# A one-core transformer block (two attention branches, 32 experts): attention work in another order, and an out-projection in plain float32

### Which function is being tuned?

```python
h = rms_norm(x, attn_norm_g)                       # x: 256 tokens x 1024, float32
qa, ka, va, qb, kb, vb, gate_pre = split(h @ w_in) # w_in: 1024 x 6400
ya = diff_attention(...)        # 8 heads, each softmax1 - lam * softmax2, then a norm
yb = swa_attention(...)         # 16 heads in a window, a sink per head
g  = sigmoid(gate_pre).reshape(256, 2, 1024)
mix = g[:, 0] * ya + g[:, 1] * yb
x = x + mix @ w_out             # 1024 x 1024
x = x + moe_ffn(rms_norm(x, ffn_norm_g))  # top 4 of 32 experts, 1024 -> 2048 -> 1024
```

### What was edited?

- `ScalarE`: half a weight split per slot, after the exponentials of the item, where both halves came ahead of them every second slot. The bias line is made in slot 1 rather than at the start.
- Gate units come in the order 2, 0, 1, 3 (before 2, 3, 1, 0), and the mix's transposes go in three groups of blocks, (0 to 3), (4, 5), (6, 7), of which the first two need neither the last unit nor the last items.
- The out-projection reads unsplit float32 weights and an unsplit float32 mix: 8 products where there were 24, in the order (0,0), (1,0), (0,1), (1,1) of (t, d), with the first router half inside the last of them. Ring buffers 4 and 5 are free once the projection is over.
- Small loads go from GpSimd's and ScalarE's queues to SyncE's, and GpSimd makes its constants ahead of the first norm.

```diff
--- before.py
...
+++ after.py
...
 ORDER = [("q_b", 0), ("kv_b", 0), ("q_a", 0), ("k_a", 0), ("v_a", 0), ("q_b", 1),
-         ("q_a", 1), ("k_a", 1), ("v_a", 1), ("gate", 2), ("gate", 3), ("gate", 1), ("gate", 0)]
+         ("q_a", 1), ("k_a", 1), ("v_a", 1), ("gate", 2), ("gate", 0), ("gate", 1), ("gate", 3)]
...
 B_SPLIT = {1: (0, 1), 2: (2, 3), 3: (4,), 4: (5,), 5: (6,)}
-EARLY_BLOCKS, LATE_BLOCKS = (0, 1, 6, 7), (2, 3, 4, 5)
-MIX_BLOCKS = (EARLY_BLOCKS, LATE_BLOCKS)
+MIX_BLOCKS = ((0, 1, 2, 3), (4, 5), (6, 7))
...
 
 def last_dense_use(buf):
 
-    return max(g for g in range(N_DENSE) if buf in (dense_buf(g), hi_buf(g)))
+    return max(g for g in range(N_DENSE) if buf == dense_buf(g) or g < N_IN and buf == hi_buf(g))
 
 
 def first_col(c):
...
         TR = [bank[3:5], bank[5:7]]
-        OUT = [bank[0:2], [bank[2], bank[0]]]
-        LG = [bank[1], bank[7]]
+        OUT = [[bank[0], bank[2]], [bank[1], bank[0]]]
+        LG = [bank[7], bank[1]]
...
 
+        def mix_bank(t, g):
+
+            return (TR[t][0], TR[t][1], (O, QT)[t])[g][:, 0:P * len(MIX_BLOCKS[g])]
+
...
             sp.dma_start(g1_rows[:, :], attn_g.rearrange("a (k p) -> (a k) p", p=P)).then_inc(g1_in, 16)
+
+            def bcast(src, n):
+                return bass.AP(src.tensor, src.offset, [[0, P], [1, n]])
+
+            def small_loads():
+
+                for i, v in enumerate((lq1, lk1, lq2, lk2)):
+                    sp.dma_start(lamv[:, i, :], bcast(v, HD)).then_inc(lam_in, 16)
+                sp.dma_start(rw[:, :, :].rearrange("p (j r) n -> p j (r n)", r=2),
+                             router_w[0].rearrange("(j p r) n -> p j (r n)", p=P, r=2)).then_inc(misc_in, 16)
...
+                    for n in range(3):
+                        sp.dma_start(b_rest[NE * n:NE * (n + 1), :], b_gu[0]).then_inc(bgu_in, 16)
+                if g == DENSE_RING - 1:
+                    small_loads()
 
             def load(n, src):
                 dst = ring[:, n % RING, :, :].rearrange("p k n -> p (k n)").rearrange("p (k n) -> p k n", k=src.shape[1])
...
 
-            for m in sorted(range(RING), key=last_dense_use):
+            free_first = sorted(range(RING), key=last_dense_use)
+            for m in free_first:
                 if last_dense_use(m) < N_IN:
                     sp.wait_ge(proj_mm, TT * (last_dense_use(m) + 1))
                 else:
-                    sp.wait_ge(out_mm, N_OUT + last_dense_use(m) - N_IN + 1)
+                    sp.wait_ge(out_mm, TT * (last_dense_use(m) - N_IN + 1))
                 load(m, job_chunk(0, m))
-                if m == 0:
+                if m == free_first[1]:
                     sp.wait_ge(proj_mm, N_UNITS)
                     for t in range(TT):
                         sp.dma_start(xres[:, t, :], x[0, t * P:(t + 1) * P, :]).then_inc(x_again[t], 16)
                     load_extra(1, 1)
-                if m == 1:
+                if m == free_first[3]:
                     sp.wait_ge(mixT_mm, 3)
                     sp.wait_ge(mix_ready, 1 + TT)
                     load_extra(0, 0)
...
-
-            pool.wait_ge(first_in[1], 16)
-            for r in range(3):
-                pool.dma_start(b_rest[NE * r:NE * (r + 1), :], b_gu[0]).then_inc(bgu_in, 16)
-            pool.dma_start(rw[:, :, :].rearrange("p (j r) n -> p j (r n)", r=2),
-                           router_w[0].rearrange("(j p r) n -> p j (r n)", p=P, r=2)).then_inc(misc_in, 16)
-            pool.dma_start(sink[:, :], bcast(sinks, NH_SWA)).then_inc(misc_in, 16)
-            pool.dma_start(rb[:, :], bcast(router_b, NE)).then_inc(misc_in, 16)
...
-            act.wait_ge(line_mm, 1)
-            nc.scalar.activation(pT[0:NBUCKET, 0, 1, :], bank[7][0:NBUCKET, 0:LINE], ACT.Copy).then_inc(line_sb, 1)
-            act.wait_ge(line_sb, 1)
-
-            act.dma_start(bias_line, pT[0:NBUCKET, 0, 1, :]).then_inc(line_out, 16)
 
             def split_hi(c, halves=(0, 1)):
 
...
@@ -594,6 +596,14 @@
             for t in range(TT):
                 act.wait_ge(x_in[t], 16)
                 nc.scalar.activation(yb[:, t, :], h[:, t, :], ACT.Square, accum_out=ssx[:, t:t + 1]).then_inc(xsq, 1)
+            split_hi(1, (0,))
+
+            def store_line():
+
+                act.wait_ge(line_mm, 1)
+                nc.scalar.activation(pT[0:NBUCKET, 0, 1, :], bank[5][0:NBUCKET, 0:LINE], ACT.Copy).then_inc(line_sb, 1)
...
@@ -689,22 +699,20 @@
 
             def mixT_out(n):
 
-                t, g = (n, 0) if n < TT else (n - TT, 1)
+                t, g = divmod(n, MIX_GROUPS)
+                k0, k1 = MIX_BLOCKS[g][0], MIX_BLOCKS[g][-1] + 1
                 act.wait_ge(mixT_mm, n + 1)
-                for i in range(2):
-                    k0 = MIX_BLOCKS[g][2 * i]
-                    last = nc.scalar.activation(mixT_hi[:, k0:k0 + 2, t * P:(t + 1) * P],
-                                                TR[t][g][:, 2 * i * P:2 * (i + 1) * P].rearrange("p (b s) -> p b s", b=2),
-                                                ACT.Copy)
-                last.then_inc(mixT_hi_ready, 1)
+                nc.scalar.activation(mixT[:, k0:k1, t * P:(t + 1) * P],
+                                     mix_bank(t, g).rearrange("p (b s) -> p b s", b=k1 - k0),
+                                     ACT.Copy).then_inc(mixT_ready, 1)
 
             for s in range(N_SLOTS):
                 if s == N_UNITS - 1:
-                    for n in range(TT):
+                    for n in range(MIX_GROUPS - 1):
                         mixT_out(n)
                 unit_out(s)
-                if s % TT == 0:
-                    split_hi(s // TT + 1)
+                if s == 1:
+                    store_line()
                 if is_normed(s - 1):
                     qk_out(s - 1)
                 if s - T_LAG in ITEM_AT:
@@ -716,22 +724,26 @@
                     item_exp(s - FIRST_ITEM_SLOT)
                 if ITEM_AT.get(s - PV_LAG, ITEMS) < NH_DIFF:
                     item_out_squares(s - PV_LAG - FIRST_ITEM_SLOT)
+                c, b = divmod(s + 3, 2)
+                if c < N_IN:
+                    split_hi(c, (b,))
                 for n in B_SPLIT.get(s, ()):
                     if n not in (1, 3):
                         split_bias_act(n)
 
-            mixT_out(TT)
-            split_hi(N_DENSE - 1)
-            mixT_out(TT + 1)
+            mixT_out(MIX_GROUPS - 1)
+            mixT_out(MIX_GROUPS)
+            mixT_out(MIX_GROUPS + 1)
+            mixT_out(MIX_GROUPS + 2)
 
             def x1_square(t, d):
-                act.wait_ge(x1_ready, N_OUT * t + d + 1)
+                act.wait_ge(x1_ready, TT * d + t + 1)
                 xs = slice(d * CH, (d + 1) * CH)
                 nc.scalar.activation(h2[:, t, xs], xres[:, t, xs], ACT.Square,
                                      accum_out=ssh[:, t, d:d + 1]).then_inc(x1sq, 1)
 
...
                     item_scores(s - FIRST_ITEM_SLOT)
-                if s // TT + 1 < N_DENSE - 1:
+                if s // TT + 1 < N_IN:
                     split_lo(s // TT + 1, (s % TT,))
...
                                                 ALU.subtract).then_inc(b_split, 1)
-                if s == N_UNITS - 5:
+                if s == N_UNITS - 6:
                     gated(slice(0, q), va[:, :, 0:q], unit_of("kv_b", 0) + 1, ITEM_ORDER.index(1) + 1)
                     gated(slice(D + q, D + 3 * q), yb[:, :, q:3 * q], unit_of("gate", 2) + 1, ITEM_ORDER.index(13) + 1)
                 if s == N_UNITS - 3:
-                    gated(slice(D + 3 * q, 2 * D), yb[:, :, 3 * q:D], unit_of("gate", 3) + 1, ITEM_ORDER.index(15) + 1)
+                    gated(slice(q, 3 * q), va[:, :, q:3 * q], unit_of("gate", 0) + 1, ITEM_ORDER.index(5) + 1)
+                    mixed(q, 3 * q, 3)
                 if s == N_UNITS - 2:
                     gated(slice(D, D + q), yb[:, :, 0:q], unit_of("gate", 1) + 1, ITEM_ORDER.index(9) + 1)
-                    mixed(0, q, 4)
+                    mixed(0, q, 4).then_inc(mix_ready, 1)
                     gated(slice(3 * q, D), va[:, :, 3 * q:D], unit_of("gate", 1) + 1, ITEMS)
-                    mixed(3 * q, D, 5).then_inc(mix_ready, 1)
                 if s == N_UNITS - 1:
-                    for n in range(TT):
-                        mix_lo(n)
-                    gated(slice(q, 3 * q), va[:, 0:1, q:3 * q], N_UNITS - 1, ITEMS, slice(0, 1))
-                    mixed(q, 3 * q, 6, slice(0, 1)).then_inc(mix_ready, 1)
-            gated(slice(q, 3 * q), va[:, 1:2, q:3 * q], N_UNITS, ITEMS, slice(1, 2))
-            mixed(q, 3 * q, 7, slice(1, 2)).then_inc(mix_ready, 1)
-            mix_lo(TT)
-            split_lo(N_DENSE - 1)
-            mix_lo(TT + 1)
+                    gated(slice(D + 3 * q, 2 * D), yb[:, 0:1, 3 * q:D], N_UNITS - 1, ITEM_ORDER.index(15) + 1, slice(0, 1))
+                    mixed(3 * q, D, 6, slice(0, 1)).then_inc(mix_ready, 1)
+            gated(slice(D + 3 * q, 2 * D), yb[:, 1:2, 3 * q:D], N_UNITS, ITEM_ORDER.index(15) + 1, slice(1, 2))
```

(143 more changed lines are left out.)

### What did one profiled run look like?

The page is one execution under the profiler, slowest core; times in us unless marked ns, Lnnn a source line. Parts: engine busy times, 40 slices in busy tenths (PEclk is TensorE's granted clock), DMA queues, the critical chain, the costliest instruction groups (busy, mean ns, idle before and its releaser), DMA issues.

```text
span 1209.0 us, 13836 instructions
## 1 busy us (share of the span) xinstructions
PE 1095.3 (91%) x5185; PEld 535.6 (44%) x5185; DVE 344.6 (29%) x789; ACT 254.4 (21%) x485; POOL 73.8 (6%) x133
## 2 busy tenths in 40 slices
PE   6899997789999898989899899989898989898988
PEld 4678786673443434343434342434342424243433
DVE  4577755641221212121212121212121202020212
ACT  4675755311111101010101010101010111110101
POOL 4532410000000000000000000000000000000000
PEclk9999998889999999999999999999999999999999
DMA  9644433497899999999999999999999999999995
GB/s 304 215 166 166 130 118 137 159 381 313 320 428 427 431 425 432 427 427 431 426 431 427 428 430 427 430 428 428 428 428 429 428 429 428 428 429 429 428 428 224
DMA packets 47073, 442.14 MB, mean 366 GB/s; under 512 B 4540, under 2 KB 5640, under 8 KB 22120
## 3 DMA queue, kind: packets, MB, share of 16 engines
q1 hardware_dynamic: 44720, 436.23, 86.6%
q0 software_dynamic: 1680, 5.39, 1.6%
q10 hardware_dynamic: 648, 0.19, 0.1%
HBM read 440.69 MB, written 1.10 MB: 365 GB/s over the span
## 4 chain that ended last, share of the span: by engine, by line
PE 64%; DMA 25%; ACT 4%; issue 3%; POOL 2%; DVE 2%; SPq 1%; POOLq 0%; DVEq 0%
PE bank L1364 40%; DMA ring<-in_expert_w_gate_up 24%; PE bank L1139 20%; ACT ring_r L585 2%; PE bank L1393 1%; PE bank L1385 1%; PE bank L1144 1%; ACT e L660 1%; SPq L387 1%; DMA kT_b<-in_bucket_one_hot 1%; POOL rs L526 0%; DMA bt<-bias_line 0%; POOL rso L543 0%; POOL ss L525 0%; PE bank L1237 0%
## 5 line engine op out<-in xcount | busy, mean ns | idle before, releaser
L1364 PE MATMUL bank<-ring,r_k 128*64 128x512 f32 x3040 | 692.1, 607 | 71.0 <-DMA ring<-in_expert_w_gate_up 64.0
L1364 PEld LDWEIGHTS bank<-ring,r_k 128*64 128x64 f32 x3040 | 234.8, 139 | 496.1 <-issue 494.1
L1087 DVE TENSOR_TENSOR xres<-xres,bank 128x512 f32<-128x512 f32 x68 | 46.7, 687 | 396.0 <-PE bank L1139 396.0
L1093 DVE TENSOR_SCALAR gates<-bank 128x256 f32<-128x256 f32 x64 | 27.2, 424 | 306.4 <-PE bank L1364 306.4
L1139 PE MATMUL bank<-ring_r,xres_r 128*128 128x512 f32 (+1 forms) x416 | 107.4, 401 | 3.4 <-ACT ring_r L585 2.4
L757 ACT ACTIVATE pT<-bank 128x256 f32<-128x256 f32 x16 | 6.1, 383 | 420.7 <-PE bank L1407 420.7
L1139 PEld LDWEIGHTS bank<-ring_r,xres_r 128*128 128x128 f32 x416 | 77.3, 196 | 19.5 <-issue 3.8
L1139 PEld LDWEIGHTS bank<-pT,yb 128*128 128x128 f32 x544 | 68.6, 201 | 14.0 <-issue 13.0
L1139 PE MATMUL bank<-pT,yb 128*128 128x128 f32 x544 | 73.0, 289 | 1.0 <-DVE pT L1047 1.0
L766 ACT ACTIVATE r_qb<-bank 128x512 f32<-128x512 f32 x32 | 19.1, 597 | 246.0 <-PE bank L1364 246.0
L809 DVE TENSOR_TENSOR ring_r<-ring,ring_r 128x2048 fp32r<-128x2048 f32 (+1 forms) x30 | 66.3, 2215 | 13.9 <-ACT ring_r L585 13.9
(11 more groups left out here) (182 smaller groups left out, 610.3 us busy)
## 6 DMA issues: line engine op xcount, KB each, us to landing
ring<-in_expert_w_gate_up SPq DMA_DIRECT2D x126, 2048.0 KB, 17.1
ring<-in_expert_w_down SPq DMA_DIRECT2D x64, 2048.0 KB, 17.1
ring<-in_w_in SPq DMA_DIRECT2D x11, 2048.0 KB, 8.6
bt<-bias_line POOLq DMA_DIRECT2D x16, 256.0 KB, 3.7
ring<-in_w_out SPq DMA_DIRECT2D x2, 2048.0 KB, 7.7
ring<-in_w_in SPq DMA_DIRECT2D x3, 1024.0 KB, 7.4
r_hq<-in_x SPq DMA_DIRECT2D x2, 512.0 KB, 4.0
xres<-in_x SPq DMA_DIRECT2D x2, 512.0 KB, 3.9
```

Source lines behind the costliest of these rows:

```text
L1087: nc.vector.tensor_tensor(xs, xs, Z[t][:, :], ALU.add).then_inc(scat_read, 1)
L1093: nc.vector.tensor_scalar(gate_c[:, n % 2, :], src[:, 0], LIMIT, None, ALU.min).then_inc(gate_ready, 1)
L1364: last = nc.tensor.matmul(ps[half, :], lhsT[:, k0 + r, half], chunk_row(m + a, r, c0, first), start=opens and r == 0, stop=closes and r == ...
```

### How long did it take before?

| | |
|---|---|
| time, median of 3 runs | 1212.52 us (1212.32 to 1215.3) |
| the profiled execution | 1210.73 us, span 1209.0 us |
| TensorE products busy | 1095.3 us (91%) |
| VectorE, ScalarE, GpSimd busy | 344.6, 254.4, 73.8 us |
| DMA, mean over the span | 442.14 MB, 366 GB/s |
| from about 280 us on | 425 to 432 GB/s in nearly every slice |

### What was expected?

The weight stream bounds the experts' part, so the end follows their products' start. Sum: -7.5 - 2.7 - 7 - 4 + 8 = -13.2 us, from 1212.5 to 1199 us, 8 times in 10 between 1191 and 1207.

### Did it help?

The kernel now needs 1.5% less time.

The changed kernel takes 1194.69 us (median of 4 runs, 1193.29 to 1195.36) against 1212.42 us: ratio 0.9847, 95% interval 0.983 to 0.9865, so 17.7 us off. The prediction was 1199 us, 1191 to 1207. The profiled execution has a span of 1192.9 us (before 1209.0 us).

The account below looks back on a forecast made before the run.

Parts of the forecast that it names:

- The end moves with the start of the experts' products: Experts' part, bound by the weight stream: its end follows the moment the experts' products start, 274.5 us in the kernel before.
- run without a gap: Experts' weight stream: DMA share 0.15 before the first slice is used up, all eight buffers full, then no gap.
- Earlier buffers bring nothing: Experts' weights: filling buffers earlier gains nothing, since the stream was already waiting.
- The wait at the transposes, 7.5 us and 2.7 us behind it: Ahead of the mix's transposes: 7.5 us of TensorE's stall go; behind it 1.7 us of lower clock, about 1 of transposes.
- The splits' placing in the slots, 7 us: Half a split per slot behind the exponentials: 4 us back at the last head's squares, 3 us of waits for probabilities.
- the double split of 3.71 us: Two splits standing ahead of the last differential head's squares; placing them anew should give back 4 us there.
- The start, 4 us: Kernel start: loses the bias line's product and GpSimd's loads ahead of the first norm, 4 us off.
- The out-projection, 7 us and 1 us for the router half: Four float32 out-products go from 22 to 28 to 30 us, 7 more; second router half behind the last, 1 more.
- the two readings behind the price of a float32 product: 32 experts' records in 7.02 us, four called full-array in 1.91 us: 7.0 to 7.6 us for an out-product's 16 records.
- stall, slow clock behind it and splits in the slots: Before the transposes and in the slots: 7.5 us of stall, 2.7 us behind it and 7 us of splits come off.

### Why the prediction held, and which terms were off

**The main cause.** ScalarE and VectorE work in program order, and the splitting of weights stood ahead of work that TensorE was waiting for. With half a split per slot placed behind the exponentials and squares, and nothing else changed, the old kernel took 1197.7 us instead of 1213.2 us: 15.4 us, where the whole change brought 17.7 us. By the start of the experts' products it is 13.6 of 16.5 us. Nearly 8 us of these arise at one place, ahead of the mix's transposes, where VectorE had to split a half of the out-weights before the gates and waited 5.07 us for ScalarE's part. The page "PSUM — Partial Sum Buffer" of the Trainium skill (Engine vs sequencer instructions) calls the queues of ScalarE, VectorE and GpSimd strictly first in, first out. The trace agrees: the gates began at 221.36 us, right behind that split, though the last head's output had been ready at 214.1 us.

**The end moves with the start of the experts' products: right.** They start 16.5 us earlier and the span is 16.1 us shorter. In all eight kernels that were profiled, from 934.5 to 935.8 us pass from that start to the end of the span. Just before the experts' first slice is used up the DMA stream is nearly idle in both kernels (share 0.15 before, 0.00 after). The forecast had it run without a gap from there, and that is not so: its share is 0.51 from 300 to 310 us before, and 0.52 from 285 to 295 us after. On the page of the profile the experts' weights run at 425 to 432 GB/s from about 330 us on, in every slice but the last. As both kernels have the gap, it changes nothing in the difference. "DMA: Bandwidth & Descriptors" of the Trainium skill (Where 436 GB/s comes from) gives a ceiling of 435 GB/s for the ports; the rate lies just under it. The same section gives about 358 GB/s as the limit of HBM for a core, which this core passes; here the measurement decides.

**Earlier buffers bring nothing: right, to within 1 us.** With 4 MB of experts' weights loaded only after the out-products, as before, the changed kernel took 1194.95 against 1194.69 us.

**The wait at the transposes, 7.5 us and 2.7 us behind it: right in size, but tied too closely to the float32 out-projection and the gates.** Either of two edits removes most of it. The float32 out-projection alone, under the old gates, cut the wait from 7.6 to 0.2 us; the placing of the splits alone cut it to 2.0 us. With the old gates put back into the changed kernel no such wait returned. So the float32 products were not needed for most of this gain.

**The splits' placing in the slots, 7 us: somewhat too much, and put at the wrong place.** The placing alone had brought TensorE 5.3 us ahead when it reached the last unit but one. The forecast took 4 us of its 7 from the double split of 3.71 us ahead of the last head's squares. But TensorE stood still for only 0.65 us there, and with the splits placed anew its lead grew by only 0.6 us over the last two units up to that place. It had 4.0 us of lead before the last heads (1.2 us from the first units, 2.8 us from two waits at earlier items, which went), and 0.7 us more came at the longest wait, which fell from 5.0 to 3.7 us.

**The start, 4 us: right, as far as the runs resolve it.** Putting the old start back cost 4.1 us; single profiles give 2.4 to 4.9 us. TensorE's first instruction came at 5.47 us instead of 8.26 us, when it had waited for the table of the bias line. Which of the moved loads and constants gives the rest was not tried.

**The out-projection, 7 us and 1 us for the router half: 2 us too much.** Eight float32 products took 7.03 us where 24 in float32r had taken 5.48 us. From the start of the first out-product to the end of the last, the kernel before took 26.6 us and the changed one 32.3 us, 5.7 us more; with the float32 products in the old order it was 31.8 us, so the new order saves nothing there. From there to the experts' products it was 14.4 us before and 14.5 us after: the router half, forecast at 1 us, costs next to nothing. One of the two readings behind the price of a float32 product was no full-array one: the four records of 1.91 us contract over 32 rows. The other reading gave 7.0 us, and that is what was measured. "FP8 and Floating Point Precision" of the Trainium skill (TensorE Precision Notes) says that true float32 takes four passes through the array. The trace agrees: 879 ns for a product of 512 columns against 228 ns in float32r, a factor of 3.85. So three split products (685 ns) are cheaper on TensorE than one in float32.

**A step that was missing: the narrow gate unit.** The forecast gave the gates' order no price of its own. It moves the only unit of 256 columns from beside the last heads to the end. With the old order and grouping put back, the experts' products started 3.1 us later; TensorE waited 3.7 us instead of 2.2 us for the probabilities of one late item, and at a granted clock of 0.55 to 0.77 the work behind that wait took 9.3 us instead of 6.5 us. The times themselves, 1197.29 against 1194.69 us, have overlapping intervals, and order and grouping were put back together, so the cause of these 3 us is argued from one profile of each and not shown.

**Why the gain was larger than forecast.** The forecast gain was 13.2 us, the measured one 17.7 us. By the start of the experts' products it was 16.5 us:

| term | forecast | measured |
|---|---|---|
| stall, slow clock behind it and splits in the slots | 17.2 off | 16.8 off |
| out-projection and router half | 8 added | 6.0 added |
| start, gates' order and grouping, order of the out-products, buffers | 4 off | 5.7 off |

The first two rows are read from the old kernel with the float32 out-projection and the placing of the splits together, at the last unit and at the experts' start; the third is what the changed kernel gains on that one. The remaining 1.2 us are between profiles and medians: the profiled execution of the kernel before took 1210.73 us, 1.7 us less than its median. The third row is a difference of two single profiles, and its parts do not add up: putting the old start back delayed the experts' products by 4.8 us and the old gates by 3.1 us, 7.9 us in all. So the total is sound and its division uncertain by some 2 us.

What stays open: the changed kernel with a split out-projection was not tried. With the old gates the float32 one cost 2.5 us where the splits were well placed, 1200.2 against 1197.7 us. Whether that holds with the new order, so that the changed kernel would be faster without it, isn't shown.

### What carries over to other kernels?

On engines that work in program order, put bulk preparation (splits, casts, copies for later units) behind the short work that the busiest engine waits for, and in small pieces. Before paying TensorE time to be rid of such work, move it: moved alone it gave 15.4 us here; removed for the last two units, at the price of float32 products, it gave 4.9 us. Where work units differ in length, it may pay to run the long ones while others' latency has to be covered; here that rests on one profile of each order.

### What did the runs show of the hardware?

- A loss in the granted clock came with the wait: after 7.6 us of idle TensorE the clock granted was 0.50 (the lower level, 1.2 GHz) in the next 2.2 us and the eight transposes took 1.97 us; after a wait of 0.2 us, with the float32 out-projection alone, the same eight took 1.10 us. With the old gates put back into the changed kernel it came behind a wait of 3.7 us too (0.55 from 185 to 190 us); in the changed kernel, behind a wait of 2.2 us, it did not (1.00).
- A GpSimd power of 128x8 elements took 1.67 us in the kernel before, and stands in the path of every normed unit; nothing in these runs varied it.
